# A hybrid decoder layer on eight cores: transposes moved from TensorE to DMA, the forget gate from GpSimd to ScalarE

### What does this kernel compute?

```python
def decoder_layer(x, c, s0, lb, ...):
    mod = (silu(c) @ w_ada + b_ada)[:, None, :]
    sh1, sc1, g1, sh2, sc2, g2 = split(mod, 6)
    h = rmsnorm(x, norm_pre_mix) * (1.0 + sc1) + sh1
    zq, zf, zi, zg, zu, zv = split(h @ w_in)
    oa, s_new = hgrn2_mixer(zq, zf, zi, zg, lb, gnorm_w, s0)   # f = lb + (1-lb) sigmoid(zf), k = 1 - f,
                                                               # S_t = diag(f_t) S_{t-1} + k_t v_t^T, o_t = S_t^T q_t
                                                               # rmsnorm(o, gnorm_w) * silu(zg)
    ob, v_rows = chunk_mlp_mixer(zu, zv, ...)                  # gelu(zu) * (tril(w_s) @ layernorm(gelu(zv)) + b_s)
    m = concatenate([oa, ob]) @ w_out
    x = x + g1 * rmsnorm(m, norm_post_mix)
    h2 = rmsnorm(x, norm_pre_ffn) * (1.0 + sc2) + sh2
    f = (silu(h2 @ w_gate) * (h2 @ w_up)) @ w_down
    return x + g2 * rmsnorm(f, norm_post_ffn), s_new, v_rows
```

### Which lines change?

- The keys (`kt`, 17 times 128 x 512 bf16) and the mixed outputs (`tr`, 17 times 128 x 1024 bf16) are transposed by DMAs from SyncE's queue; ScalarE's copies go. The recurrence's gain is multiplied once into w_out's rows by VectorE.
- The FFN's norms of all prompt tiles (groups A to D, 16 tiles) go in pairs: VectorE multiplies the rows by rstd and by the gain spread over the partitions, GpSimd (groups A and B) or VectorE (C and D) adds the spread shift in bf16, and a DMA transposes each tile. The spread rows are made once by 16 TensorE matmuls. `trc` stays for groups 0 to 3.
- ScalarE makes the forget gate and the key factor (`forget`, `key_factor`); GpSimd's `forget` goes.
- Orders change with it: w_out's projection comes earlier in rounds 21 to 24, the first four blocks of a segment go to one half of the tiles before the other, and groups 2 and 3 are loaded from ScalarE's queue.

```diff
-UNITS = [(0, j, 0) for j in range(3)] + [(0, j, 1) for j in range(3)] + ...
+UNITS = [(0, j, 0) for j in range(4)] + [(0, j, 1) for j in range(4)] + ...
+PAIR_AT = {0: ("C", 1), 2: ("D", 0), 4: ("D", 1)}
+BY_DMA = [(p, q) for p in ("A", "B", "C", "D") for q in range(2)]
@@ TensorE
-            out += [("sc", m), ("kt", m), ("spt", m)]
+            out += [("sc", m), ("spt", m)]
-        if m is not None:
-            out.append(("tr", m))
-            def key_transposes(i):
...
-            def mixed_transposes(i):
...
             def state_step(i):
-                e.wait_ge(*e_kc.by(i))
+                e.wait_ge(*l_kt.by(i))
             def project_out(i):
-                e.wait_ge(*e_oT.by(i))
+                e.wait_ge(*l_oT.by(i))
+            def spread(n):
+                take("bc", n)
+                e.wait_ge(*md_done(4 - n))
+                for c in range(8):
+                    i_ = e.matmul(pp[3][:, c * 128:(c + 1) * 128], lhsT=bc(Gs[:, 2 + n, c, 0:1], [[0, 128]]), rhs=ident[:], start=True, stop=True)
+                i_.then_inc(*e_bc.at(n))
@@ gate_up
-                    e.wait_ge(*(e_hS.by(("S2", 1)) if part == 2 else e_h.by(((("A", "B"), ("C", "D"))[sg_][part], 7))))
+                        p = (("A", "B"), ("C", "D"))[sg_][part]
+                        e.wait_ge(*l_h[0].by((p, 1)))
+                        e.wait_ge(*l_h[1].by((p, 1)))
@@ ScalarE
+                e.wait_ge(*e_th.by((g, h)))
+                for hh, c0, w in heads_of(g, h):
+                    i_ = e.activation(out=fb[:, c0:c0 + w], in_=tb[:, c0:c0 + w], func=AF.Identity, scale=AB[:, 4 + hh:5 + hh], bias=AB[:, hh:hh + 1])
+            def key_factor(g, h):
...
+                    i_ = e.activation(out=kb_of(g, h)[:, c0:c0 + w], in_=tb[:, c0:c0 + w], func=AF.Identity, scale=AB[:, 8 + hh:9 + hh], bias=AB[:, 4 + hh:5 + hh])
-            def keys_out(i):
...
-            def mixed_out(i):
...
+            def spread(n):
+                e.wait_ge(*e_bc.by(n))
+                e.activation(out=xa[:, 2 + n, :], in_=pp[3][:, :], func=AF.Copy).then_inc(*e_bcc.at(n))
@@ VectorE
+                if p in BY_DMA:
+                    e.wait_ge(*e_bcc.by(1))
+                    for t in range(2):
+                        e.scalar_tensor_tensor(out=xa[:, t, :], in0=xa[:, t, :], scalar=rp[:, 1, 2 * p[1] + t:2 * p[1] + t + 1], in1=xa[:, 2, :], op0=ALU.mult, op1=ALU.mult).then_inc(*e_xs.at((p, t)))
+            def shift(p):
+                for t in range(2):
+                    e.wait_ge(*e_xs.by((p, t)))
+                    e.tensor_tensor(out=normed[t], in0=xa[:, t, :], in1=xa[:, 3, :], op=ALU.add).then_inc(*e_hv.at((p, t)))
+                if R == 9:
+                    e.wait_ge(*l_wo.by(0))
+                    e.tensor_scalar(out=wO[:, 0:4 * D], in0=wO[:, 0:4 * D], scalar1=gnh[:, 0:1], scalar2=None, op0=ALU.mult).then_inc(*e_suD.at("gw"))
@@ GpSimd
+            def shift(p):
+                for t in range(2):
+                    e.wait_ge(*e_xs.by((p, t)))
+                    e.tensor_tensor(out=normed[t], in0=xa[:, t, :], in1=xa[:, 3, :], op=ALU.add).then_inc(*e_hb.at((p, t)))
-            def forget(g, h):
...
@@ SyncE
+            def pair_transposed(p):
...
+                for t in range(2):
+                    c0 = (2 * p[1] + t) * 128
+                    e.wait_ge(*(e_hb if p in BY_DMA[:-4] else e_hv).by((p, t)))
+                    e.dma_start(out=hT[:, HBUF[p[0]], :, c0:c0 + 128], in_=normed[t], transpose=True).then_inc(*l_h[t].at(p))
+            def keys_transposed(i):
+                e.wait_ge(*e_kf.by(i))
+                if i > 1:
+                    e.wait_ge(*e_ds.by(i - 1))
+                e.dma_start(out=ktok_of(i).rearrange("p (h k) -> p h k", h=4), in_=kf_of(i), transpose=True).then_inc(*l_kt.at(i))
+            def mixed_transposed(i):
+                e.wait_ge(*e_on.by(i))
+                e.wait_ge(*e_ob.by(i))
+                if i != 1:
+                    e.wait_ge(*e_wo.by(before(i)))
+                e.dma_start(out=oabT[:], in_=oab[:], transpose=True).then_inc(*l_oT.at(i))
@@ SyncE, in each round after load_x and the first store_s0
+                if m is not None:
+                    mixed_transposed(m)
+                if R < 23:
+                    keys_transposed(R - 6)
```

More of the change, by code:

```diff
@@ L26 @@
 ROUNDS = range(8, 25)
+EARLY = 21
 F_, Q_, I_, V_, G_, U_ = 0, 1, 2, 3, 4, 5
@@ L116, in pe_order @@
         if m is not None:
-            out += [("sc", m), ("kt", m), ("spt", m)]
+            out += [("sc", m), ("spt", m)]
         if R == 9:
             out.append(("gr", 0))
+        if s in NORM_OF_SLOT:
+            trc = [("trc", NORM_OF_SLOT[s], c) for c in CBLOCKS.get(r, ())]
+        else:
+            trc = []
         seqs = [("seq", j) for j in SEQ_AT.get(R, [])]
-        out += units[0:1]
+        if R >= 21:
+            out.append(("wo", x))
         if R == 21:
-            out.append(("kt", 0))
+            out += units[0:1]
         out += seqs[0:1]
@@ L130, in pe_order @@
             out += [("gb", 0), ("q",) + gh]
-        if s < 5:
-            out += [("trc", NORM_OF_SLOT[s], c) for c in CBLOCKS.get(r, ())]
-        if x is not None and R < 24:
+        if R == 16:
+            out.append(("bc", 1))
+        out += trc
+        if x is not None and R < 21:
             out.append(("wo", x))
         if R == 21:
[L136 to L140, removed]
+            for u, q in zip(units[1:], seqs[1:]):
+                out += [u, q]
+        elif R > 21:
+            out += units[0:1]
+            for u, q in zip(units[1:], seqs[1:]):
+                out += [q, u]
         if v is not None:
@@ L319, in build_nc @@
         slot_of = {b: n % NRING for n, b in enumerate(BLOCKS)}
-        l_xa = [Ev("ld_xa%d" % t, GROUP_NORMS, 16) for t in range(4)]
+        l_xa = [Ev("ld_xa%d" % t, ["0", "1"] + (BY_DMA if t < 2 else []), 16) for t in range(4)]
+        l_xb = [Ev("ld_xb%d" % t, ["2", "3"], 16) for t in range(4)]
         l_xS = Ev("ld_xS", ["S1"], 16)
@@ L565, in sequence @@
                 i_.then_inc(*e_sds.at(j))
-            def mixed_transposes(i):
[L568 to L573, removed]
             def project_out(i):
                 take("wo", i)
-                e.wait_ge(*e_oT.by(i))
+                e.wait_ge(*l_oT.by(i))
                 if i == 1:
-                    e.wait_ge(*l_wo.by(0))
+                    e.wait_ge(*e_suD.by("gw"))
                 for half in range(2):
@@ L695, in pe_program @@
                 else:
-                    {"sc": scores, "kt": key_transposes, "spt": spatial, "ds": state_step, "o": outputs, "tr": mixed_transposes,
-                     "wo": project_out, "gr": gate_rows, "dn": down}[nm](key[1])
+                    {"sc": scores, "spt": spatial, "ds": state_step, "o": outputs,
+                     "bc": spread, "wo": project_out, "gr": gate_rows, "dn": down}[nm](key[1])
         def act_program(e):
@@ L708, in act_program, with load_group @@
             junk_before = [None]
+            def load_group(p):
+                for t in range(4):
+                    i = FIRST[p] + t
+                    e.dma_start(out=xa[:, t, :], in_=xp_t[i - 1]).then_inc(*l_xb[t].at(p))
             def oi_copy():
@@ L927, in act_program @@
                     gate_rows_spread(0)
-                if x is not None and R < 24:
+                if R == 16:
+                    spread(1)
+                if x is not None and R < EARLY:
                     out_square("m", x)
+                if r == 3 and R > 8 and s + 1 in NORM_OF_SLOT:
+                    load_group(NORM_OF_SLOT[s + 1])
                 if R == 21:
-                    for c in range(4):
-                        modulate("B", c)
-                for n, (u, j) in enumerate(zip(units[1:], seqs[1:])):
-                    sequence(j)
-                    silu(u)
-                    if R == 21 and n == 0:
-                        for c in range(4, 8):
-                            modulate("B", c)
-                if R == 24:
-                    out_square("m", x)
+                    for u, j in zip(units[1:], seqs[1:]):
+                        sequence(j)
+                        silu(u)
+                        if u == units[2]:
+                            norm_squares(("B", 1))
+                elif R > 21:
+                    silu(units[0])
+                    for u, j in zip(units[1:], seqs[1:]):
+                        sequence(j)
+                        silu(u)
                 if R == 16:
                     norm_squares("S1")
-                if R == 20:
-                    norm_squares("B")
-                if r == 0 and s < 5:
+                if R in (16, 18, 20):
+                    norm_squares(BY_DMA[(R - 16) // 2])
+                if r == 0 and s in NORM_OF_SLOT:
                     norm_squares(NORM_OF_SLOT[s], range(2))
@@ L948, in act_program @@
                     values(v)
-                    if r == 0 and s < 5:
```

(125 more changed lines are left out.)

225 lines of the change are left out of this document (100 added, 125 removed).

### What did one profiled run look like?

One profiled execution on the slowest core, in us unless ns is written; L12 is line 12 of the kernel. 1 busy time (PEld: TensorE's weight loads), 2 busy tenths in 40 slices (PEclk: granted clock), 3 DMA queues, 4 the chain that ended last, 5 costly groups with the idle time before them and its releaser, 6 DMA issues.

```text
span 975.7 us, 15912 instructions; the slowest of 8 cores (961.6 to 975.7 us)
## 1 busy us (share of the span) xinstructions
PE 856.2 (88%) x5104; PEld 437.7 (45%) x5104; DVE 395.0 (40%) x617; ACT 310.5 (32%) x647; POOL 428.5 (44%) x490
## 2 busy tenths in 40 slices
PE   0488877997998897798796999999999999999995
PEld 0333534554554453444342443444455555554442
DVE  1177368776867874556530321111222211121111
ACT  3123554454456454533222411123222111211010
POOL 4235566777787778524251462123222222201333
PEclk9889889999999998999998999999999999999998
DMA  9999982595251136959949999924248667701232
GB/s 177 156 153 190 163 159 47 93 215 94 65 188 52 44 130 110 162 130 176 201 69 214 117 158 138 95 87 184 104 86 81 66 66 71 73 9 44 107 109 87
DMA packets 158161, 113.89 MB, mean 117 GB/s; under 512 B 94577, under 2 KB 140785, under 8 KB 158082
## 3 DMA queue, kind: packets, MB, share of 16 engines
q0 software_dynamic: 124848, 49.82, 46.2%
q1 hardware_dynamic: 33234, 63.06, 19.9%
HBM read 139.86 MB, written 22.81 MB: 167 GB/s over the span
## 4 chain that ended last, share of the span: by engine, by line
PE 57%; DMA 14%; issue 10%; DVE 8%; POOL 7%; ACT 3%; POOLq 0%; SPq 0%; DVEq 0%; ACTq 0%
PE pp L456 37%; PE pp L624 15%; DMA wI<-w_in 4%; DMA tb<-w_gate 3%; DMA qk<-w_up 3%; DMA xa<-xp 2%; PE pp L646 2%; PE pp L487 2%; ACT junk L719 1%; POOL xr L1483 1%; DMA Gbc<-s 1%; DVE mt L1190 1%; DVE xa L1017 1%; DVE Pb L1060 1%; POOL fb L1407 1%
## 5 line engine op out<-in xcount | busy, mean ns | idle before, releaser
L456 PE MATMUL pp<-hT,qk 128*128 128x512 bf16 x880 | 203.0, 385 | 4.8 <-DMA qk<-w_up 1.9
L456 PEld LDWEIGHTS pp<-hT,qk 128*128 128x128 bf16 x880 | 85.7, 99 | 106.4 <-issue 15.2
L456 PE MATMUL pp<-wI,hT 128*128 128x512 bf16 x512 | 121.9, 394 | 11.5 <-DMA wI<-w_in 5.6
L1190 DVE SCALAR_TENSOR_TENSOR mt<-pp,rm,Gbc 128x1024 f32<-128x1024 f32 x34 | 43.5, 1280 | 155.0 <-POOL rm L1370 155.0
L719 ACT ACTIVATE junk<-pp 128x128 bf16<-128x128 f32 (+1 forms) x102 | 53.6, 525 | 161.3 <-PE pp L624 136.4
L1483 POOL TENSOR_TENSOR xr<-mt,xr 128x1024 f32<-128x1024 f32 x34 | 80.3, 2361 | 48.6 <-DVE mt L1190 48.6
L1368 POOL TENSOR_SCALAR rm<-ssm 128x1 f32<-128x1 f32 x34 | 7.7, 227 | 207.0 <-ACT junk L719 207.0
L1220 DVE TENSOR_TENSOR wI<-Pb,pp 128x512 bf16<-128x512 f32 x43 | 29.6, 688 | 142.2 <-ACT Pb L869 142.2
L1220 DVE TENSOR_TENSOR wI<-Pi,pp 128x512 bf16<-128x512 f32 x45 | 31.0, 688 | 135.0 <-ACT Pi L869 135.0
L456 PEld LDWEIGHTS pp<-wI,hT 128*128 128x128 bf16 x512 | 50.7, 101 | 75.7 <-issue 22.8
L1505 POOL DMA_DIRECT2D qk<-w_gate x33 | 29.9, 907 | 113.8 <-PE pp L456 113.7
(11 more groups left out here) (257 smaller groups left out, 1317.0 us busy)
## 6 DMA issues: line engine op xcount, KB each, us to landing
x1d<-xr SPq DMA_DIRECT2D x17, 512.0 KB, 3.3
xr<-x1d SPq DMA_DIRECT2D x17, 512.0 KB, 3.2
qk<-w_gate POOLq DMA_DIRECT2D x33, 256.0 KB, 9.3
xa<-xp SPq DMA_DIRECT2D x16, 512.0 KB, 13.0
xr<-xp SPq DMA_DIRECT2D x16, 512.0 KB, 9.6
xa<-x1d SPq DMA_DIRECT2D x16, 512.0 KB, 7.4
yp<-xr SPq DMA_DIRECT2D x16, 512.0 KB, 2.6
qk<-w_up POOLq DMA_DIRECT2D x22, 256.0 KB, 9.2
```

Source lines behind the costliest of these rows:

```text
L456: i_ = e.matmul(out, lhsT=lhs(kc), rhs=rhs(kc), start=(kc == 0), stop=(kc == 7))
L1190: e.scalar_tensor_tensor(out=mt[:], in0=pr[:, :], scalar=rm[:, 0:1], in1=Gbc[:, smp, :], op0=ALU.mult, op1=ALU.mult).then_inc(*e_mt.at((ki ...
```

### How fast was the old version?

| | |
|---|---|
| median of 3 runs | 982.6 us (979.59 to 984.44) |
| the profiled execution | 977.38 us, span of its slowest core 975.7 us |
| spans of the eight cores | 961.6 to 975.7 us |
| busy, share of the span | PE 88%, PEld 45%, DVE 40%, ACT 32%, POOL 44% |
| chain that ended last | PE 57%, DMA 14%, issue 10%, DVE 8%, POOL 7%, ACT 3% |
| idle TensorE, largest releaser | DVE xa L1017 into the transposes of L646, 24.9 us, one of them 17.8 us |

### Did it help?

The edit cost 1.6% of the run time.

| | before | after |
|---|---|---|
| median of 3 runs | 982.6 us | 996.32 us (995.42 to 998.32) |
| ratio to before, 95% interval | | 1.0158 (1.0121 to 1.0196) |
| span of the profile's slowest core | 975.7 us | 996.8 us |
| spans of the eight cores | 961.6 to 975.7 us | 969.6 to 996.8 us |

A forecast was written before the change was run, and what follows sets the result against it. TensorE was taken to bound the kernel; 10 us from groups C and D, 13 of work and 4 of waits in the rounds less 3 for spreading, and 2 for the forget gate, less 1 for weights, gave 957 us (934 to 979).

The forecast's parts named there:

- that the transposes stay hidden: SyncE's queue: a 512 KB transfer lands after 7.4 us; transposes carry less, have most of a round, so no wait expected.
- The counter-case: Each round waits 3 to 4 us behind bulk loads, 60 us over 17 rounds against 35 saved: 1,008 us; slower 0.13.
- Removed work: TensorE: 38 us of transposes leave, some 3 us of spreading matmuls come back; ceiling 35 us of work.
- The rounds were put at 14 us less: Rounds: 13 us of work and 4 us of waits go, less 3 us for spreading gain and shift.
- half of the removed work reaches the end: Rounds: VectorE is nearly as long as TensorE and gets more work, so about half of the rest counts.
- The spreading of gain and shift: TensorE: sixteen matmuls that spread gain and shift give some 3 us back, priced like the f32 transposes.
- The part from the FFN's first down projection on: FFN, groups C and D: TensorE never pauses there, so about 10 us of their removed work count in full.
- The forecast of 26 us of gain: Whole kernel: the summed gain, about 26 us, before 1 us is taken off for weights at the FFN's start.
- the forget gate, put at 2 us: Ahead of the scan: the gate leaves GpSimd, which idled 17.2 us for ScalarE's tanh; shorter chain, 2 us in all.

### Why was the prediction wrong?

**Main cause.** Of the transposes moved to DMA, two cost more than all of them saved: the keys of tile 1 landed 21 to 25 us after their issue and the keys of tile 5 after 6.5 to 15 us, because they met bulk loads (w_out, w_ada, x, the groups before the mixer) in DMA engines that were full (a share of 1.09 from 112 to 136 us). TensorE waited 14.4 us for the first on the slowest core and 8.4 us for the second there, and came back at a lower granted clock (0.50 from 135.8 to 140.3 us). The two rounds got 11.3 and 8.5 us longer as medians of the cores. With those two key transposes alone put back on TensorE, the kernel went from 1.0158 to 0.9958 of the kernel before. That is 2.0% or 20 us, as much as the two rounds had lost, and more than the whole loss.

**The step that failed: that the transposes stay hidden, since they carry less than a load of 512 KB and have most of a round to land.** The forecast took the price from the loads of stored rows for the FFN, a median of 7.4 us over a later stretch of the kernel. In quiet stretches the transposes were quicker than that, 2.4 us for 128 KB of keys and 3.0 us for 256 KB of mixed outputs. But in the stretch that mattered the landing times stood in the trace of before as well: on core 3 the six loads of 512 KB that SyncE issued from 111.7 to 114.3 us took 9.1 to 21.1 us to land, in the view of the DMA issues from 111.5 to 114.8 us:

```profile
xa<-xp SPq DMA_DIRECT2D x4, 512.0 KB, 18.6
xr<-xp SPq DMA_DIRECT2D x2, 512.0 KB, 10.6
```

A median over the kernel hid exactly the places where it would hurt. And the slack was not most of a round: on the slowest core the first keys were issued at 112.62 us, and TensorE was ready for them at 121.4 us, 9 us later. Of the 22.96 us to landing some ten went by before the transpose's first packet moved (122.67 us), behind two loads of x in its own queue; the rest it spent among the packets of the other queues' loads. The Trainium skill says in "DMA: Bandwidth & Descriptors", section "Queues, rings and completion order", that each DMA engine goes round the queues that have work, packet by packet; the trace agrees in so far as the first key transpose (135.6 us) landed together with w_out (135.3 us) and the last tile of group 2 (135.4 us), which came over other queues.

**The counter-case was right in kind and wrong in shape.** The forecast's strongest way to a slower kernel put the danger at 3 to 4 us in every round, 60 us in all, behind bulk loads. The transposes did come late behind bulk loads, but in two rounds almost alone, for 20 us.

**It is the loads, and moving them didn't help here.** When the loads were held back until the two key transposes had landed, these landed in 2.4 to 3.6 us, but tile 2's keys then took 13 to 16 us, its round went from 20.8 to 30.1 us, tile 5's stayed at 25.0 us with a wait for w_ada instead, and the kernel stayed at 1.0123 of the kernel before. A transpose that is in no hurry counts too: with the mixed outputs alone back on TensorE, tile 5's round lost its 10 us and its keys landed in 4.6 to 8.1 us; before that a mixed output's transpose (18.1 us to landing on one core) had stood ahead of them in SyncE's queue.

**Removed work: 35 us were forecast to leave TensorE, and its busy time fell by 20.4 us.** The instructions went as counted, 300 fewer. But the f32 transposes, put at half of 42.5 us, gave 18.2: those of groups A to D were the quick ones, 275 ns each and 17.6 us in all before, and those of groups 0 to 3, which stayed, had taken 356 ns each. And other work ran slower, in the same number: the 272 matmuls of w_out's projection took 73.0 us instead of 63.3 (430 against 387 ns each). The sixteen right behind the wait for tile 5's keys took 550 ns each, in a stretch with a granted clock of 0.62. The two late keys are not all of that, since with these two on TensorE the 272 still took 75.2 us on that kernel's slowest core.

**The rounds were put at 14 us less, and they got longer.** The forecast counted 13 us of removed work and 4 us of waits there, less 3 us for the spreading. Tiles 1 to 16 took 381.2 us before and 409.4 after; with the two keys on TensorE they still took 392.0, and with the state update's old PSUM bank as well 384.8. That half of the removed work reaches the end is shown by no run: with all 17 keys and 17 mixed outputs back on TensorE the kernel took 0.9968 of before (0.9935 to 1.0), with only the two keys 0.9958 (0.9918 to 0.9997). Why the work saved on TensorE doesn't show is open; VectorE, which the forecast had named as nearly as long, was busy 39.72 of 48 us in two rounds after the change and 36.79 before.

**Two terms of the sum were off.** The spreading of gain and shift was put at 3 us; its matmuls took two times 2.00 us, and w_out's projection of tile 9 then waited 3.97 us for ScalarE to empty the same two banks, 8 us in all; tile 9's round got 4.9 us longer. And the change of PSUM banks was not priced: the state update went into the ring of four that the f32 transposes use, so that the fourth transpose of a norm waited for VectorE to finish the state, 7.2 us in four rounds. With the old bank (and the two keys on TensorE) these waits were gone, tiles 3, 4, 7 and 8 took 85.0 instead of 94.7 us, and the kernel ran at 0.9897 of before against 0.9958 with the two keys alone; these intervals overlap.

**What held.** The part from the FFN's first down projection on, with groups C and D, where TensorE hardly pauses, was put at 10 us less: it took 344.5 instead of 351.7 us, 7.2 us less, and 8.2 less with the two keys on TensorE. The forecast of 26 us of gain was too high also without the late keys: then the gain was 0.4% (about 4 us), and about 1.0% (10 us) with the bank as well.

**What stays open.** Tiles 14 to 16 take 7.6 us longer after the change. There TensorE waits 7.4 us (mean of the cores) for one mixed output's transpose and 5.9 us for one of the FFN's norms, and 13.0 us on the slowest core, in ten pieces, for ScalarE's copies of the sample states (`hSb`; 8.9 us in two pieces before). In the experiments those rounds moved by a few us either way; the new order of units and sample steps there was not tried alone. Nor was the forget gate, put at 2 us: VectorE's idle time before the scan fell from 50.4 to 15.1 us (slowest cores), but no run tells what that is worth.

### What carries over to other kernels?

A transpose moved from TensorE to DMA changes from a piece of work of known length (0.39 us for four of 128 x 128, and 0.6 us of ScalarE for the copy) into a wait that depends on what else is in the DMA engines at that moment: 2.4 us in quiet stretches, up to 25 us here. Price it at the landing times of the loads that are in flight in that very stretch, not at a median over the kernel, and count from its issue to the first instruction that needs it. Where it must meet bulk loads, leave that one on TensorE: two of 50 were enough here to undo the loss. When steps leave a ring of PSUM banks or new ones enter it, look up again who empties the bank that the next step takes.

### What did the hardware show?

- A DMA transpose between SBUF tiles is quick on its own: 2.4 us from issue to landing for 128 x 512 bf16, 3.0 us for 128 x 1024. The Trainium skill says in "Advanced Engine Details and Errata", section "X-Bar Transpose (TRN2)", that transposes are as fast as regular DMAs; here the time to landing is close, but not the time per byte: 3.0 us for these 256 KB, and 2.6 us at the median for the quickest group of plain stores, of 512 KB.
- It comes in small packets. SyncE's queue (q1) went from the first line below to 76178 packets and 69.75 MB, although the loads of groups 2 and 3 left it for ScalarE's queue (the second line, after the change):

```profile
q1 hardware_dynamic: 33234, 63.06, 19.9%
...
q10 hardware_dynamic: 1152, 4.19, 1.6%
```

- So the 50 transposes brought 44096 packets and 10.9 MB, 247 bytes a packet, and 9.5% of the 16 engines' span where the 63.06 MB before took 19.9%. By these lines a byte of a transpose kept the engines busy some 2.8 times as long as a byte of the queue's traffic before (an estimate over the whole kernel, with the other queues' traffic in both).
- One idle stretch of 14.39 us cost TensorE more than itself: eight matmuls of 128 x 512 took 3.41 us just after it, at a granted clock of 0.50, and eight of the same kind 1.76 us some 10 us later, at 1.00.
